# A bidirectional DeltaNet and attention layer on 8 cores: splits of the first period, the first zb of each head and the sliding-window rows take other places in the order, own rows load behind the first x, and the first head's query matmuls lag two k

### Which function is being tuned?

```python
n = rmsnorm(h, norm_mix_g)
proj = n @ w_in                      # (512, 2048) @ (2048, IN_WIDTH), float32
qkv_dn, z_dn, b_f, b_b, a_f, a_b, q_sw, k_sw, v_sw = split_proj(proj)
qkv_dn = short_conv(qkv_dn, conv_w)  # centred, 5 taps, SiLU
y_dn = bidir_gated_deltanet(qkv_dn, z_dn, ...)   # 8 heads of 128, chunks of 64, a scan each way
y_sw = window_gqa(q_sw, k_sw, v_sw, sink, bias)  # |i-j| <= 128
h = h + concat([y_dn, y_sw]) @ w_out
h = h + memory_cross_attn(rmsnorm(h), rmsnorm(mem), w_q, w_kv, w_o)
f = rmsnorm(h)
h = h + (silu(f @ w_gate) * (f @ w_up)) @ w_down  # D_FF = 5632
return rmsnorm(h)
```

### Which lines change?

In `events`: in period 0 the split of a weight tile stands right before the first piece of the tile two behind it (it had slots of its own in the list), and the split of the third tile stands ahead of slot 0; `u0`, the copy that makes a head's first `zb`, moves from slot 0 of the next period to slot 22 of the head's own; the splits of `xs` move from slots 12 to 19 of period 7 to slots 0 to 7 of period 8. In the start: the core's own rows (`xo_raw`) load behind the first weight tile and the first quarter of x; their split (`xq`) comes at k = 2 on ScalarE and VectorE; TensorE's query matmuls of head 0 lag two k; the reduction `xo_acc` moves from k = 3 to k = 9; GpSimd's square, copy and memsets of own rows move in between the sums of squares. In the loads: `xs_raw` comes behind q tiles 1 and 5 (behind z tiles 7 and 11 before), and six `skv` tiles, not four, stand ahead of `mem_raw`.

```diff
@@ events(i)
+        if i == 0 and s == 0:
+            out += [("hi", N_DN + KD // 2 + LEAD), ("lo", N_DN + KD // 2 + LEAD)]
         if s == 0:
-            out += ([("u0", 0)] if i else []) + fill[:1]
+            out += fill[:1]
             fill = fill[1:]
+        if i < H and s == 22:
+            out.append(("u0", i))
...
-        if i < H - 1:
+        if 0 < i < H - 1:
             out += [(kind, N_DN + (i + 1) * KD // 2 + at[s]) for kind, at in (("hi", HI_SLOTS), ("lo", LO_SLOTS)) if s in at]
-        out += fill
+        for piece in fill:
+            if i == 0 and piece[1] % 4 == 0:
+                out += [("hi", N_DN + piece[1] // 4 + LEAD), ("lo", N_DN + piece[1] // 4 + LEAD)]
+            out.append(piece)
...
-            if 12 <= s < 20:
-                out.append(("xs", s - 12))
         if i == H:
             if s < 8:
                 out.append(("q", 8 + s))
+                out.append(("xs", s))
@@ tensor_dn
-            pe.matmul(ps[2][:, 0:2 * BW], parts[0][:, 0:DH], xq[:, k, :], start=st, stop=False, skip_group_check=True)
-            ins = pe.matmul(ps[2][:, 0:BW], parts[1][:, 0:DH], xq[:, k, 0:BW], start=False, stop=sp_, skip_group_check=True)
+            if h > 0:
+                query(n, k)
+        def query(n, k):
+            i, off, st, sp_ = NTH[n], (k % 2) * 3 * DH, k == 0, k == KD - 1
+            wq_hi, wq_lo = (t[:, i % R_W, off:off + DH] for t in (w_hi, w_lo))
+            pe.matmul(ps[2][:, 0:2 * BW], wq_hi, xq[:, k, :], start=st, stop=False, skip_group_check=True)
+            ins = pe.matmul(ps[2][:, 0:BW], wq_lo, xq[:, k, 0:BW], start=False, stop=sp_, skip_group_check=True)
             if k % 2:
                 ins.then_inc(S("mm_done"), 1)
...
-            if k == 0:
-                pe.wait_ge(S("xq_lo"), 1)
...
+            if k == 2:
+                pe.wait_ge(S("xq_lo"), 1)
+            for late in ([k - 2] if 2 <= k < KD - 1 else [k - 2, k - 1, k] if k == KD - 1 else []):
+                query(N_DN + late // 2, late)
@@ scalar_dn (vector_dn the same, with the lo parts of xq)
-        act.wait_ge(S("xg"), 1)
-        act.activation(own_of(xq, 0), xg[:, :, mid], ACT.Copy)
-        act.activation(edges_of(xq, 0), window_edges(xg), ACT.Copy).then_inc(S("xq_hi"), 1)
         for k in range(KD):
+            if k == 2:
+                act.wait_ge(S("xg"), 1)
+                act.activation(own_of(xq, 0), xg[:, :, mid], ACT.Copy)
+                act.activation(edges_of(xq, 0), window_edges(xg), ACT.Copy).then_inc(S("xq_hi"), 1)
@@ vector_dn
-            if k == 3:
+            if k == 9:
                 dve.wait_ge(S("xo_sq"), 1)
                 dve.tensor_reduce(xo_acc[:, :], ...
...
-                    dve.wait_ge(S("vt"), h + 1)
+                    dve.wait_ge(S("vt"), e + 1)
                     dve.wait_ge(S("zeroed"), 1)
-                    dve.tensor_copy(B["zb"][0:OWN, 0, :], B["vt"][0:OWN, hp, 0, :]).then_inc(S("z"), 1)
+                    dve.tensor_copy(B["zb"][0:OWN, 0, :], B["vt"][0:OWN, e % 2, 0, :]).then_inc(S("z"), 1)
@@ gpsimd_dn
-        after(pool_own, pool, pool.memset(B["ATf"][:, :, :], 0.0))
-        pool.tensor_tensor(xo_raw[:, :, :], xo_raw[:, :, :], xo_raw[:, :, :], ALU.mult).then_inc(S("xo_sq"), 1)
-        pool.memset(B["nb"][:, :, :], 0.0).then_inc(S("zeroed"), 1)
-        pool.tensor_copy(xo32[:, :, :], xg[:, :, mid]).then_inc(once("xo32")[0], 1)
         for k in range(1, KD):
+            if k == 4:
+                pool.tensor_tensor(xo_raw[:, :, :], xo_raw[:, :, :], xo_raw[:, :, :], ALU.mult).then_inc(S("xo_sq"), 1)
+            if k == 7:
+                pool.tensor_copy(xo32[:, :, :], xg[:, :, mid]).then_inc(once("xo32")[0], 1)
+            if k == 10:
+                pool.wait_ge(*once("xo32"))
+                after(pool_own, pool, pool.memset(B["ATf"][:, :, :], 0.0))
+                pool.memset(B["nb"][:, :, :], 0.0).then_inc(S("zeroed"), 1)
@@ sync_all
-        sp.dma_start(xo_raw[:, :, :], a["xs"][:, :, WIN - EDGE:WIN + OWN + EDGE]).then_inc(S("xo_in"), 16)
         for q in range(4):
             w_load(sp, q, a["w_dn"][q])
             sp.dma_start(x_raw[:, 4 * q:4 * q + 4, :], ...
+            if q == 0:
+                sp.dma_start(xo_raw[:, :, :], ...
...
-            if n in (7, 11):
-                q = n // 4 - 1
+        for n in range(KD):
+            w_load(sp, N_Q + n, a["w_q"][n])
+            if n in (1, 5):
+                q = n // 4
                 sp.dma_start(XS["xs_raw"][:, 8 * q:8 * q + 8, :], ...
-        plain(N_Q, KD, "w_q")
...
-        for n in range(4):
+        for n in range(6):
             w_load(sp, N_SKV + n, a["w_skv"][n])
```

More of the change, by code:

```diff
@@ L933, in vector_dn @@
         dve.tensor_tensor(wghl[:, :, 1, :], wg[:, :, :], wghl[:, :, 0, :].bitcast(F32), ALU.subtract).then_inc(once("wgl_done")[0], 1)
-        dve.wait_ge(S("xq_hi"), 1)
-        dve.tensor_tensor(own_of(xq, 1), xg[:, :, mid], own_of(xq, 0).bitcast(F32), ALU.subtract)
-        dve.tensor_tensor(edges_of(xq, 1), window_edges(xg), edges_of(xq, 0).bitcast(F32), ALU.subtract).then_inc(S("xq_lo"), 1)
         for k in range(KD):
+            if k == 2:
+                dve.wait_ge(S("xq_hi"), 1)
+                dve.tensor_tensor(own_of(xq, 1), xg[:, :, mid], own_of(xq, 0).bitcast(F32), ALU.subtract)
+                dve.tensor_tensor(edges_of(xq, 1), window_edges(xg), edges_of(xq, 0).bitcast(F32), ALU.subtract)\
+                    .then_inc(S("xq_lo"), 1)
             dve.wait_ge(S("xh_done"), k + 1)
@@ L1755, in sync_all @@
             sp.dma_start(x_raw[:, 4 * q:4 * q + 4, :], a["xd"][:, 4 * q:4 * q + 4, :]).then_inc(S(f"x_in{q}"), 16)
+            if q == 0:
+                sp.dma_start(xo_raw[:, :, :], a["xs"][:, :, WIN - EDGE:WIN + OWN + EDGE]).then_inc(S("xo_in"), 16)
         sp.dma_start(cst[:, :], a["cst"]).then_inc(S("cst_in"), 16)
@@ L1778, in sync_all @@
             sp.dma_start(MM["mem_raw"][:, 8 * q:8 * q + 8, :], a["mem"][:, 8 * q:8 * q + 8, :]).then_inc(S(f"x_in{q}"), 16)
-        for n in range(4, KD // 2):
+        for n in range(6, KD // 2):
             w_load(sp, N_SKV + n, a["w_skv"][n])
```

### What did one profiled run look like?

One profiled execution on the slowest core, in us unless ns is written; L12 is line 12 of the kernel. 1 busy time (PEld: TensorE's weight loads), 2 busy tenths in 40 slices (PEclk: granted clock), 3 DMA queues, 4 the chain that ended last, 5 costly groups with the idle time before them and its releaser, 6 DMA issues.

```text
span 1041.0 us, 14345 instructions; the slowest of 8 cores (1029.3 to 1041.0 us)
## 1 busy us (share of the span) xinstructions
PE 868.3 (83%) x5620; PEld 484.9 (47%) x5620; DVE 395.6 (38%) x853; ACT 263.6 (25%) x501; POOL 131.6 (13%) x243
## 2 busy tenths in 40 slices
PE   2989899999999997789899989777677777677775
PEld 2767677777777753269777343222111122122121
DVE  5964767778677775346754011000000000000001
ACT  5544244353443525132444021000000000000001
POOL 5611112211122101020900000000000000000000
PEclk9989899999999999979999989899999999999998
DMA  8531122222222259872739999999999999999996
GB/s 259 185 84 49 61 73 69 73 77 77 72 70 75 81 149 340 261 235 80 258 107 315 337 325 345 319 344 327 333 337 326 342 325 343 329 333 330 331 340 217
DMA packets 67108, 232.43 MB, mean 223 GB/s; under 512 B 9312, under 2 KB 9568, under 8 KB 66016
## 3 DMA queue, kind: packets, MB, share of 16 engines
q1 hardware_dynamic: 67040, 231.51, 68.2%
HBM read 230.95 MB, written 0.52 MB: 222 GB/s over the span
## 4 chain that ended last, share of the span: by engine, by line
PE 50%; DMA 39%; DVE 5%; ACT 3%; issue 2%; POOL 0%; SPq 0%; ACTq 0%
DMA w_more<-w_g 11%; PE ps L588 9%; DMA w_more<-w_down 9%; DMA w_more<-w_up 9%; PE ps L580 8%; PE ps L591 6%; PE ps L589 6%; DMA w_raw<-w_up 5%; PE ps L656 3%; PE ps L765 2%; DMA w_raw<-w_g 2%; PE ps L771 1%; DMA w_raw<-w_z 1%; PE ps L756 1%; DMA w_raw<-w_skv 1%
## 5 line engine op out<-in xcount | busy, mean ns | idle before, releaser
L580 PE MATMUL ps<-w_more,n 128*64 128x512 f32 x592 | 152.9, 611 | 50.7 <-DMA w_more<-w_up 30.5
L588 PE MATMUL ps<-xhl,w_hi 128*128 128x512 f32 x256 | 125.5, 490 | 23.8 <-DVE w_lo L562 23.2
L580 PE MATMUL ps<-w_more,hid 128*64 128x512 f32 x304 | 84.7, 645 | 32.4 <-DMA w_more<-w_down 32.2
L580 PEld LDWEIGHTS ps<-w_more,n 128*64 128x64 f32 x592 | 32.7, 135 | 162.4 <-DMA w_more<-w_up 76.0
L562 DVE TENSOR_TENSOR w_lo<-w_raw,w_hi 128x768 fp32r<-128x768 f32 (+1 forms) x81 | 87.7, 1083 | 49.7 <-ACT w_hi L555 49.1
L591 PE MATMUL ps<-xhl,w_lo 128*128 128x512 f32 x256 | 104.1, 406 | 0.0
L589 PE MATMUL ps<-xhl,w_hi 128*128 128x512 f32 x256 | 103.5, 404 | 0.0
L1722 DVE TENSOR_SCALAR usb<-ps,st 128x512 f32<-128x512 f32 x11 | 8.3, 751 | 202.3 <-PE ps L580 202.3
L555 ACT ACTIVATE w_hi<-w_raw 128x768 fp32r<-128x768 f32 (+1 forms) x81 | 71.8, 888 | 44.4 <-PE ps L615 12.7
L1632 ACT ACTIVATE gT<-ps 128x256 f32<-128x256 f32 x11 | 4.2, 385 | 291.9 <-PE ps L1516 291.9
L588 PEld LDWEIGHTS ps<-xhl,w_hi 128*128 128x128 f32 x256 | 49.9, 195 | 39.9 <-issue 26.8
(11 more groups left out here) (333 smaller groups left out, 1493.8 us busy)
## 6 DMA issues: line engine op xcount, KB each, us to landing
w_more<-w_down SPq DMA_DIRECT2D x76, 512.0 KB, 18.8
w_more<-w_up SPq DMA_DIRECT2D x73, 512.0 KB, 18.9
w_more<-w_g SPq DMA_DIRECT2D x70, 512.0 KB, 18.9
w_raw<-w_dn SPq DMA_DIRECT2D x64, 384.0 KB, 3.5
w_more<-w_out SPq DMA_DIRECT2D x26, 512.0 KB, 9.9
w_raw<-w_g SPq DMA_DIRECT2D x18, 512.0 KB, 18.9
w_raw<-w_z SPq DMA_DIRECT2D x16, 512.0 KB, 7.7
w_raw<-w_q SPq DMA_DIRECT2D x16, 512.0 KB, 5.6
```

The source lines that it names most:

```text
L580: ins = pe.matmul(ps[bank][half_rows[half], :], x_half, sides[:, half], start=start, stop=stop)
L588: pe.matmul(o, wh, h_, start=start and clears, stop=False, skip_group_check=skip)
```

### What were the times without the change?

| what | before |
|---|---|
| time, median of 2 runs | 1058.02 us (1054.5 to 1061.54) |
| profiled execution, own time | 1042.85 us |
| its span, slowest core | 1041.0 us |
| granted TensorE clock, mean of that core | 0.963 |
| TensorE busy / VectorE / ScalarE / GpSimd | 83% / 38% / 25% / 13% |
| HBM read | 230.95 MB |
| chain that ended last | PE 50%, DMA 39%, DVE 5%, ACT 3% |

### What was expected?

TensorE was taken to bound the kernel up to about 376 us, then the DMA stream. Terms 2 + 6 + 6.5 + 1 + 1 were written as 16 us, 15 kept: 1043 us, 1031 to 1055 in 8 of 10 cases.

### What happened to the run time?

Faster: a run takes 1.0% less time than it did.

The changed kernel took 1035.55 us (median of 14 runs) against 1045.58 us of the kernel before (13 runs in all, the two of the table above among them). In some executions of any of these kernels the cores of a die show a lower granted clock and the time is some per cent longer; ratios and intervals leave those out. The ratio is 0.990, 95% interval 0.987 to 0.9929: 10 us, or 1%, faster. The profiled execution took 1035.08 us, 7.8 us less than that of the kernel before, with a span of 1033.3 us on its slowest core (core 0).

What follows compares the result with a forecast made beforehand.

Steps and rivals of the forecast that it cites:

- The bound: Whole kernel: TensorE sets the pace to about 376 us, then the DMA stream, so every microsecond won before moves it.
- The start: Start: TensorE begins about 3.5 us earlier, waits for the split at k = 2, xo_acc comes later; 2 us won.
- Splits of period 0: Period 0, from 65 us: split ahead of the gates saves 2.5 us of wait and 3.5 of 6 us slow clock.
- zb in period 1: Period 1, 110 to 115 us: zb at slot 22 saves 4 us, and 2.5 us of half clock after it.
- zb in later periods: Periods after period 1: perhaps 1 us won.
- xs: Period 8, first skv tile: same bytes stand ahead, so moving xs gives 1 us at most; splits fit in the wait.
- The other side: xs splits delay period 8's scan 1 us in each of 8 slots, GpSimd slows start 3 us: about 1062 us.

### Why the prediction held in direction and range, and where its parts were wrong

The forecast was 15 us less, and 10 us less were measured, 1035.55 against 1045.58 us; the direction and the range of 1031 to 1055 us held. The number forecast, 1043 us, owes its place in part to luck. It was 15 us off 1058.02, the median of two runs, and all 13 runs of the kernel before give 1045.58. 15 us off that would have been 1030.6, just below the range. The terms also add up to 16.5 us (2 + 6 + 6.5 + 1 + 1), not to the 16 that was written.

What made the kernel faster is that the copy of each head's first zb (the first input of its scan) no longer stands behind the window's scales on VectorE. With it alone put back where it was, the changed kernel took 1048.4 us (ratio to the kernel before 1.002 against 0.990), that is 12.5 us. In the trace before, TensorE waited 4.85 us for the first of these copies, and its clock was at half speed for 5 us behind it. So all other changes together gained nothing without this one. With xs, the sliding-window rows, alone put back the kernel took 1039.2 us, 3.7 to 4.7 more. The new start seems to have taken 3.4 us away again: with the old start and all else changed the kernel took 1032.2 us, though the intervals of the ratios overlap (0.984 to 0.990 against 0.987 to 0.993); in the traces the same stretch is 5.7 us shorter. The parts overlap, so they do not add up to 10 exactly.

**The bound.** The forecast put TensorE's order as the bound up to the last DeltaNet piece and the stream behind it, so that all that is won before passes on. The traces agree in the main: the raw rows of head 7 are done 4.3 us earlier (373.7 to 369.4), the eviction of the query rows starts 8.8 us earlier, and the spans are 7.1 us shorter in the median of the cores. So not quite all is passed on, 1.7 us are lost behind the query rows.

**The start: wrong, by 6 us.** It was counted as 2 us won, since TensorE would start earlier, wait at k = 2, the third of its 16 slices, for the core's own rows, and have the reduction xo_acc later on VectorE. TensorE did start earlier, 13.07 us and not 18.4. But the stage ended at 61.0 us and not at 57.0. The query matmuls of head 0 now lag two k behind the others, and the forecast missed that this also delays the signal that frees a tile of the ring of three split weights. ScalarE works its list in order, and the last of these waits stood ahead of the Ln with which the norms of the rows begin: it came at 58.49 us, where the sums were done at 56.1. With the lag ended at k = 3, the start took 1.5 us less, TensorE's gap behind it fell from 2.3 to 0.4 us, and period 0 took 1.7 us less, with the clock at 1.00 from 60 to 80 us. The other 2.5 us are not settled. VectorE is full there, begins 5.3 us earlier, idles for 3.2 to 3.9 us at k = 2 for own rows that land later, and has their split inside the stage. Two attempts to take out one of these causes each brought in another cost: with the lag ended and GpSimd's work on own rows back ahead of its sums the start ended at 61.4 us; with the own rows split at k = 4 and no lag behind that, at 61.7. Both are later than the 59.5 with the lag ended alone.

**Splits of period 0: mechanism right, size by core.** Counted were 2.5 us of wait and 3.5 of slow clock. With the same start, period 0 fell from 49.8 to 46.8 us in the median: 3 us, half of the count. It was counted from one core, core 5, the slowest of its trace: cores 4 to 7 gained 5.0 us in the mean (core 5 itself 2.8) and cores 0 to 3, which had been slow for a shorter time, 1.0. The wait behind the gates' chain went, and the tiny matmuls did not bring the clock down: it was 1.00 up to 80 us on seven of eight cores. But TensorE then arrived early at the norms of k, whose chain over ScalarE and VectorE holds two table loads of 1.28 us and a weight split. On core 6 it was busy 2.67 of 5 us there, and the clock fell to 0.87 and 0.79. The forecast took the time before as TensorE's own; under the slow clock it had hidden part of another engine's chain. In the changed kernel itself only 1.0 us is left in the median. The gap at the end of the new start brings the clock down to 0.52 to 0.71 from 60 to 65 us on seven cores, and period 0 takes 2.0 us longer than with the old start.

**zb in period 1: right.** 6.5 us were counted for the hole and the slow clock behind it; period 1 fell from 49.6 to 43.8 us, and rose by 5.2 us when zb alone was put back.

**zb in later periods: right in length, but the clock behind its waits was not counted.** 1 us was counted. Periods 2 to 6 fell from 216.8 to 216.0 us, as counted. With zb alone put back two cores show these 216.8 us again, but six show 218.4, with a clock of 0.75 to 0.92 at the head of period 3, and their z and q stage takes 70.9 to 73.6 us, that of the two 67.8 and 68.2. At the head of period 7 the old place leaves a wait of 2.0 us. The same wait is followed by 10 us at 0.55 and 0.76 on core 0 and by full clock on core 5. This wait stood in the trace of before as well; the forecast read period 1 alone.

**xs: the step was wrong.** It said that the same bytes stand ahead of the first skv tile, so that at most 1 us could come of it. The bytes are the same, but the step looked at the stream only, and the gain does not come from there: with xs back, TensorE waits 3.7 us for z tiles in the mean of the cores, in the changed kernel 4.7 us for q tiles, and from 370 to 450 us the stream moves 305 GB/s with xs back (core 3) against 286 (core 0 of the changed kernel). What was missed stands in period 7. There the splits of xs stand ahead of a zb on VectorE, and TensorE waits 1.6 to 1.8 us for it on every core, before the change too (1.75 us on core 0). Moving xs gave 3.7 to 4.7 us in time, of which 2.3 lie in the stage itself; the rest is not located. That the splits of xs fit in ScalarE's idle time held: it still waits 7.06 us for the skv tile behind them.

**The other side.** The fear was a time of about 1062 us, from GpSimd's moved work slowing the start by 3 us with no gain of clock, and from xs splits that hold up the scan in period 8. The start did get 4 us longer and the clock still fell behind it, but 1.5 us of that is the lag, and GpSimd's work put back did not shorten the start. That the xs splits hold up the scan shows nowhere: the wait for nb is 7.1 us in the changed kernel and 8.1 with xs back. It was at their old place that they did.

### What carries over to other kernels?

Before an operation is made to lag, look for what its completion frees: here a ring slot, and through an engine that works in order, everything behind the wait for that slot. Look up every place where a pattern occurs, not only the one with the largest hole, for a 2 us wait followed by 10 us of low clock costs more than it shows in the list of waits. Look at several cores: the same wait left the clock up on two cores and brought it down on six, and the slowest core sets the time. When the same work moves to another stage, look for what stood behind it on its engine, not only at the bytes; and before a dip in GB/s is called a loss, sum the bytes over the whole stage.

### What did the runs show of the hardware?

- VectorE and GpSimd slow each other. A w_lo of 128x768 took 0.94 to 0.96 us with GpSimd idle, 2.01 to 2.05 us beside its sums of squares and 2.75 us beside its square of own rows; the split of own rows took 1.22 us in one order and 2.75 us in another. One of GpSimd's sums took 1.30 us with VectorE idle and 1.9 us beside it (two in 3.82 us). The Trainium skill, page "SBUF — State Buffer", section "Who interferes with whom", says that a VectorE instruction with two SBUF inputs contends with a GpSimd instruction that reads SBUF; both splits are of this kind, and the rows of VectorE agree.
- Behind gaps of 2 to 2.5 us the granted clock mostly fell and was still low while TensorE was busy all through: 0.50 to 0.55 from 70 to 80 us before (core 5), 0.50 to 0.61 from 60 to 75 us after (core 0), at the lower of its two levels, 1.2 GHz, for most of it. How long it stays low differs by core behind the same gap: on core 6 after, 0.67 from 60 to 65 us and 1.00 from there. Behind a 2.0 us wait it did not fall at all on two of eight cores. The gates' tiny matmuls alone did not lower it (1.00 up to 80 us with the old start on seven of eight cores).
- A table load of ScalarE took 1.28 us wherever it stood in these traces.
